# Running attention and retention steps beside weight slabs in a fused two-block transformer kernel

**Profiler page.** How to read it: one execution, slowest core, us unless ns; L and a number is a source line. 1 busy time by engine, 2 the same in 40 slices (tenths; PEclk the granted TensorE clock), 3 DMA queues, 4 the chain that set the end, 5 groups by cost and what they waited for, 6 DMA issues and landing times. The chain is left out here.

```text
span 2572.1 us, 24728 instructions
## 1 busy us (share of the span) xinstructions
PE 2303.0 (90%) x10064; PEld 1873.7 (73%) x10064; DVE 762.4 (30%) x1411; ACT 801.3 (31%) x1391; POOL 870.3 (34%) x436
## 2 busy tenths in 40 slices
PE   5999999877667999999968879999997698799998
PEld 5888888755446888887747767888785587688886
DVE  2111006955653211103244333212124342331112
ACT  3222224244334322213334222222233332323222
POOL 3444443421113344443403303444442041144441
PEclk9999999966769999999957959999997597699999
DMA  4333333300002333322202202333231031033331
GB/s 139 98 94 95 98 107 116 90 1 0 1 1 65 91 99 98 98 92 97 86 1 75 89 1 78 94 98 98 82 111 33 33 91 41 25 99 94 95 98 66
DMA packets 231536, 190.94 MB, mean 74 GB/s; under 512 B 6400, under 2 KB 192256, under 8 KB 231168
## 3 DMA queue, kind: packets, MB, share of 16 engines
q1 hardware_dynamic: 231424, 189.37, 24.3%
HBM read 187.25 MB, written 2.10 MB: 74 GB/s over the span
## 5 line engine op out<-in xcount | busy, mean ns | idle before, releaser
L510 POOL TENSOR_TENSOR w_lo<-w_raw,w_hi 128x1024 fp32r<-128x1024 f32 x326 | 787.9, 2430 | 1245.3 <-ACT w_hi L549 1244.7
L1287 PE MATMUL bank<-xt_hi,w_hi 128*128 128x512 f32 (+1 forms) x1376 | 531.3, 386 | 17.9 <-DVE xt_lo L896 14.9
L1288 PE MATMUL bank<-xt_lo,w_hi 128*128 128x512 f32 (+1 forms) x1376 | 530.3, 385 | 0.0
L1289 PE MATMUL bank<-xt_hi,w_lo 128*128 128x512 f32 (+1 forms) x1376 | 529.6, 385 | 0.0
L549 ACT ACTIVATE w_hi<-w_raw 128x1024 fp32r<-128x1024 f32 x326 | 341.5, 1056 | 454.8 <-DMA w_raw<-in_w_in 203.9
L1287 PEld LDWEIGHTS bank<-xt_hi,w_hi 128*128 128x128 f32 x1376 | 263.1, 191 | 70.5 <-DVE xt_lo L896 16.0
L1288 PEld LDWEIGHTS bank<-xt_lo,w_hi 128*128 128x128 f32 x1376 | 263.2, 191 | 50.3
L1289 PEld LDWEIGHTS bank<-xt_hi,w_lo 128*128 128x128 f32 x1376 | 263.0, 191 | 50.4
L1287 PE MATMUL bank<-w_hi,xt_hi 128*128 128x512 f32 (+1 forms) x624 | 243.6, 390 | 4.1 <-DVE xt_lo L1042 2.8
L1288 PE MATMUL bank<-w_lo,xt_hi 128*128 128x512 f32 (+1 forms) x624 | 241.9, 388 | 0.0
L1289 PE MATMUL bank<-w_hi,xt_lo 128*128 128x512 f32 (+1 forms) x624 | 241.7, 387 | 0.0
(11 more groups left out here) (210 smaller groups left out, 3150.9 us busy)
## 6 DMA issues: line engine op xcount, KB each, us to landing
w_raw<-in_w_in SPq DMA_DIRECT2D x132, 512.0 KB, 3.8
w_raw<-in_ffn_w_down SPq DMA_DIRECT2D x44, 512.0 KB, 3.6
w_raw<-in_ffn_w_gate SPq DMA_DIRECT2D x43, 512.0 KB, 3.9
w_raw<-in_ffn_w_up SPq DMA_DIRECT2D x43, 512.0 KB, 3.8
w_raw<-in_w_out SPq DMA_DIRECT2D x24, 512.0 KB, 3.6
w_raw<-in_w_branch SPq DMA_DIRECT2D x24, 512.0 KB, 3.4
w_raw<-in_w_qkv SPq DMA_DIRECT2D x16, 512.0 KB, 3.8
x_tok<-in_x SPq DMA_DIRECT2D x4, 512.0 KB, 7.4
```

The costliest lines, as they stand in the source:

```text
L510: pool.tensor_tensor(lo_slots[i], raw_slots[i], f32(hi_slots[i]), ALU.subtract).then_inc(lo_ready, 1)
L1287: pe.matmul(out_ap, ah, bh, start=first, stop=False)
L1288: pe.matmul(out_ap, ah, bl, start=False, stop=False)
L1289: return pe.matmul(out_ap, al, bh, start=False, stop=last)
```

**Timings so far.**

| | before |
|---|---|
| median of 3 runs | 2571.01 us |
| profiled execution, own time | 2573.89 us |
| profiled execution, span from first to last instruction | 2572.1 us |
| TensorE busy | 2303.0 us (90%) |
| TensorE weight loads busy | 1873.7 us (73%) |
| VectorE, ScalarE, GpSimd busy | 762.4, 801.3, 870.3 us (30%, 31%, 34%) |
| mean granted TensorE clock | 0.890 |

**Reference program.**

```python
def hybrid_layer(x, norm_g, w_in, attn_lambda, attn_subln_g, conv_w, w_branch, w_out, layer):
    h = rms_norm(x, norm_g)
    proj = h @ w_in                                   # 1024 x 8704
    (aq, ak, av, az, cx, cb, cc, cz, rq, rk, rv, rz, gates) = jnp.split(proj, split_points, axis=-1)
    a = diff_attention(aq, ak, av, lam, attn_subln_g, lam_init) * jax.nn.silu(az)   # 4 heads, 2 maps each
    c = short_conv(cx, cb, cc, conv_w) * jax.nn.silu(cz)                            # width 3, causal
    r = retention(rq, rk, rv) * jax.nn.silu(rz)                                     # 4 heads, masked decay
    g = jax.nn.sigmoid(gates).reshape(b, s, 3, 1024)
    merged = sum(g[:, :, i] * (branch_i @ w_branch[i]) for i, branch_i in enumerate((a, c, r)))
    return x + merged @ w_out
```

**Change tried.**

- In each mixing layer every attention step is followed on TensorE by one slab of the attention gate and retention projections (the order is now queries-keys-gate first, values last), and every retention step by one slab of the convolution or of the first gates. The stages that held attention or retention alone are gone.
- The four query and key pairs of the attention are transposed during the projection of the values, into buffers of their own; the two pairs of the retention after the last attention step. The first two convolution slabs run while the attention drains.
- Scores have one pair of PSUM banks (before two), and the two maps' products alternate. The merge stage uses banks 4 to 7 for its first third and then banks 0 to 3 (before it alternated between them).
- GpSimd and ScalarE prepare one slab in each step. The squares for the norms of the attention and retention outputs are taken as the outputs come. The decay table has a place of its own, over the norm gains, and is loaded early; the next norm's gain is loaded after the retention.
- SBUF is laid out anew.

The diff, cut to its core:

```diff
-    beside = {S_QKV: RING, S_FFN[1]: RING, S_LAYER0: RING, S_LAYER0 + N_LAYER: RING + 2}
+    beside = {S_QKV: RING, S_FFN[1]: RING, S_LAYER0: RING + 2, S_LAYER0 + N_LAYER: RING + 2}
...
+        turned = on("turned", [4, 4, SEQ], 0, F32R)
+        vr_hi = on("vr_hi", [NC, SEQ], 0, F32R)
+        vr_lo = on("vr_lo", [NC, SEQ], 8, F32R)
...
+        qk2 = on("qk2", [NC, D], 48)
+        az = on("az", [NC, SEQ], 48)
+        r_out = on("r_out", [NC, SEQ], 48)
+        m_lo_late = on("m_lo_late", [4, SEQ], 48, F32R)
+        rqk = on("rqk", [NC, SEQ], 56)
...
+        decay_sb = at("decay_sb", [4, SEQ], F32, gains_at)
+        gate_sb = at("gate_sb", [2, SEQ], F32, gains_at + 4 * D)
...
+        def turn_banks(t):
+
+            b = 4 + 2 * (t % 2) if t < 4 else 2 * (t % 2)
+            return bank[b][:, :], bank[b + 1][:, :]
+
+        def turned_pair(t):
+
+            i = t if t < 4 else t - 2
+            return tuple(turned[:, i, j, :] for j in range(4))
...
-                for g, c0 in enumerate((AQ, AK, AV, AZ, RQK, RV, RZ)):
+                for g, c0 in enumerate((AQ, AK, AV, AZ, RQK, RZ, RV)):
...
-                        gain(g_pre, norm_g_2[1:2, :] if l == 0 else final_norm_g_2.rearrange("(o d) -> o d", o=1),
-                             pre_in)
-                    if g == 3:
-
-                        sp.wait_ge(p2t_done, 16 * (l + 1))
-                        sp.dma_start(p2[:, :, :], decay).then_inc(decay_in, 16)
+                        sp.dma_start(decay_sb[:, :, :], decay).then_inc(decay_in, 16)
...
+                    if jj == 0:
+
+                        sp.wait_ge(r_a_done, 16 * (l + 1))
+                        gain(g_pre, norm_g_2[1:2, :] if l == 0 else final_norm_g_2.rearrange("(o d) -> o d", o=1),
+                             pre_in)
...
                     n = 16 * l + i
                     w = (i % NC + 1) * P
                     pool.wait_ge(c2_done, n + 1)
                     p = p2[:, 2 * (n % 2), 0:w]
                     pool.tensor_scalar(p, p, factor2(n % 2), 1.0, ALU.mult, ALU.mult).then_inc(pw_done, 1)
+                    lows(upto + i, upto + i + 1)
+                done = upto + 16
...
+                    highs(fill + i + 1 + LEAD)
+                    if i < 16 and c == NC - 1:
+                        dst = (az, rqk, rz, vr_hi)[h]
+                        evacuate(3 + h, lambda c: dst[:, c, :])
+                    if i == 16:
+                        act.wait_ge(w_used, conv + 1)
+                        act.activation(cc_sb[:, :], bank[4][:, :], ACT.Copy).then_inc(cc_done, 1)
...
-
-                def sub_squares():
-
+                        act.activation(o2[:, mc, cols(mh)], bank[7][:, cols(m % 2)], ACT.Copy)
+                        act.activation(sub_junk[:, m % 4, :], bank[7][:, cols(m % 2)], ACT.Square,
+                                       accum_out=sub_a[:, 4 * mc + mh:4 * mc + mh + 1]).then_inc(o2e_done, 1)
+                        act.wait_ge(o2e_done, m + 1)
...
+                    if kind == 1:
+                        dve.wait_ge(cc_done, 4 * l + t + 1)
+                        dve.wait_ge(w_used, layer_start(l) + N_PROJ_A + N_PROJ_B + i + 2)
+                        dve.tensor_tensor(u_sb[:, 2:SEQ + 2], bank[5][:, :], cc_sb[:, :], ALU.mult).then_inc(u_done, 1)
+                        dve.wait_ge(u_done, 4 * l + t + 1)
+                        if t > 0:
+                            dve.wait_ge(ch_done, 4 * l + t)
+                        link(dve.tensor_scalar(y_sb[:, :], u_sb[:, 0:SEQ], conv_w[:, t, 0:1], None, ALU.mult))
+                    if kind == 2:
...
-                s = layer_start(l)
+                start = layer_start(l)
+                fill = start + N_PROJ_A
...
                 pj = 28 * l
-                s = chunk_group(s, 3 + l)
-                for g in (1, 2):
-                    if g == 2:
-                        pe.wait_ge(pj_evac, pj + 4)
-                    s = token_group(s, bank[4 * (g % 2):4 * (g % 2) + 4])
-
-                def pair_turn2(t, qc, kc):
-                    transposes(bank[0], [qk2[:, c, qc:qc + P] for c in range(NC)])
-                    transposes(bank[1], [qk2[:, c, kc:kc + P] for c in range(NC)]).then_inc(t2_done, 1)
-
-                pe.wait_ge(rot_done, 8 * l + 4)
-                pe.wait_ge(pj_evac, pj + 12)
-                pe.wait_ge(v2lo_done, 8 * l + 4)
-                pair_turn2(6 * l, 0, 512)
...
+                def token_slab(s, q, banks, bank_free):
+
+                    ready(s)
+                    for c in range(NC):
+                        if q == 0:
+                            bank_free(c)
+                        for k in range(2):
+                            ins = three(banks[c][:, :], x_part(2 * q + k, c), slab(s, k, 2, 512),
+                                        q + k == 0, q == 3 and k == 1)
+                        if c == NC - 1:
+                            ins.then_inc(w_used, 1)
+                        elif q == 3:
+                            ins.then_inc(fl_done, 1)
+
+                def pair_turn2(t, src):
+                    qb, kb = turn_banks(t)
+                    transposes(qb, [src(c, 0) for c in range(NC)])
+                    transposes(kb, [src(c, 1) for c in range(NC)]).then_inc(t2_done, 1)
...
+                chunk_group(start, 3 + l)
+                for q in range(4):
+                    token_slab(start + 4 + q, q, bank[4:8], lambda c: None)
+                for q in range(4):
+                    token_slab(start + 8 + q, q, bank[0:4], lambda c: pe.wait_ge(pj_evac, pj + c + 1))
+                    if q == 1:
+                        pe.wait_ge(rot_done, 8 * l + 4)
+                        pair_turn2(0, qk_block(0))
+                    elif q == 2:
+                        pair_turn2(1, qk_block(1))
+                        pe.wait_ge(t2l_done, 6 * l + 1)
+                        pair_turn2(2, qk_block(2))
+                pe.wait_ge(t2l_done, 6 * l + 2)
+                pair_turn2(3, qk_block(3))
...
                 for i in range(18):
                     n = 16 * l + i
                     h, c = i // NC, i % NC
                     if i < 16:
                         w = (c + 1) * P
-                        if c == 0:
-                            pe.wait_ge(t2l_done, 6 * l + h + 1)
-                        if i >= 2:
-                            pe.wait_ge(nm2_done, n - 1)
-                        for comp in range(2):
-                            rows = slice(HD * comp, HD * comp + HD)
-                            ins = three(bank[2 + 2 * (n % 2) + comp][:, 0:w], (q2_hi[rows, cols(c)], q2_lo[rows, cols(c)]),
-                                        (k2_hi[rows, 0:w], k2_lo[rows, 0:w]), True, True)
+                        qh, ql, kh, kl = turned_pair(h)
+                        if i == 0:
+                            pe.wait_ge(t2l_done, 6 * l + 3)
+                        else:
+                            pe.wait_ge(nm2_done, n)
+                        if i == 3 * NC:
+                            pe.wait_ge(t2l_done, 6 * l + 4)
+                        for part, (a, b) in enumerate(((qh, kh), (qh, kl), (ql, kh))):
+                            for comp in range(2):
+                                rows = slice(HD * comp, HD * comp + HD)
+                                ins = pe.matmul(bank[4 + comp][:, 0:w], a[rows, cols(c)], b[rows, 0:w],
+                                                start=part == 0, stop=part == 2)
                         ins.then_inc(s2_done, 1)
-                    if c == NC - 1 and h < 3:
-                        pe.wait_ge(t2l_done, 6 * l + h + 1)
-                        pair_turn2(6 * l + h + 1, P * (h + 1), 512 + P * (h + 1))
+                        token_slab(fill + i, c, bank[0:4], filler_free(h))
+                    else:
+                        if i == 16:
+                            pe.wait_ge(nm2_done, 16 * (l + 1))
+                        feature_tile(conv + i - 16, bank[4 + i - 16][:, :])
                     if 1 <= i <= 16:
                         m = n - 1
                         pe.wait_ge(w2_done, m + 1)
-                        if i >= 2:
+                        if i == 1:
+                            pe.wait_ge(t2l_done, 6 * l + 4)
+                        else:
                             pe.wait_ge(p2l_done, m)
                         transposes(bank[6], [p2[:, 2 * (m % 2), cols(j)] for j in range(m % NC + 1)])\
                             .then_inc(p2t_done, 1)
...
                             pe.wait_ge(o2e_done, m)
                         for j in range(mc + 1):
                             ins = three(bank[7][:, cols(m % 2)], (pt2_hi[:, m % 2, cols(j)], pt2_lo[:, m % 2, cols(j)]),
-                                        (v2_hi[:, j, cols(mh)], v2_lo[:, j, cols(mh)]), j == 0, j == mc)
+                                        (va_hi[:, j, cols(mh)], va_lo[:, j, cols(mh)]), j == 0, j == mc)
                         ins.then_inc(o2_done, 1)
-
```

(217 more changed lines are left out.)

517 lines of the change are left out of this document (219 added, 298 removed).

**Predicted.** TensorE was taken to bound the mixing layers almost everywhere except four attention and retention stages; 2571 us less 249 us (386 - 137) gave 2322 us, plus about 8 us for new waits, predicted as 2330 us, range 2295 to 2395 us.

**After the run.** New time over old: 0.9042, so faster.

The changed kernel takes 2326.56 us (median of four runs, 2323.6 to 2327.71) against 2572.62 us for the kernel before on the same chip: a ratio of 0.9042, 95% interval 0.9028 to 0.9056, or 246 us less. The prediction was 2330 us.

What follows compares the result with a forecast made beforehand.

Steps and rivals of the forecast that it cites:

- some 137 us: Attention and retention stages of the mixing layers: TensorE's 259 us at about 0.53 clock become an estimated 137 us near full clock.
- 8 us for new waits: Mixed stretches: about 8 us added for first turned pairs, the single pair of score banks and the merge's first banks.
- the same sum: Four attention and retention stages: 386 us less 137 us, so 249 us removed from 2571 us, giving 2322 us.
- as reckoned (5.4): Weight slabs: sixteen take 86 us with TensorE busy throughout at a clock of 0.99, 5.4 us each.
- the single pair of score banks: Attention scores: one source of new waits, within the about 8 us added for all of them.
- The alternating products: Attention steps: alternating the two maps may give a few microseconds back.
- The other side: Mixed stretches: clock stays at half, some 480 us more, about 2800 us; chance of slower 0.04.

**Why the prediction was right.**

The prediction took the four attention and retention stages of the two mixing layers, 386 us in which TensorE was busy for 259 us at half clock, and said that beside slabs the waits vanish and the clock doubles, so that some 137 us are left; with 8 us for new waits it came to 2330 us. The kernel takes 2326.56 us instead of 2572.62 (ratio 0.9042, 95% interval 0.9028 to 0.9056).

- **Main cause.** Work that had stretches of its own, in which TensorE waited or ran at half clock, now runs beside weight slabs. The mixed stretches keep TensorE busy for 498 of 500 us at a granted clock of 1.00, and the small matmuls of the steps add about 129 us to the slabs there (500 us less 68 slabs of 5.45 us). With the slabs put back behind the attention and behind the retention, the kernel took 2462.3 us: slabs beside the steps are worth 136 of the 246 us, 92 in the attention and 42 in the retention when each was tried alone (91 and 48 by the two layers in the traces).
- **The other 108 us** are there with both stages alone again. The prediction had counted most of them in the same sum, as waits that end beside slabs, and did not tell them apart. In the first layer the lone attention took 71 us instead of 101, and the lone retention 52 instead of 81. About 11 us of this come back among slabs at full clock: the turns of six pairs and of the second branch, and the attention's last transposes and products. And TensorE's wait of 4.4 us a layer at the start of the output product, for the low part of the merged branches, is gone, which the prediction had not counted. That makes 59 - 11 + 4 = 52 of the 54 us a layer. In one retention stage TensorE's wait of 9.8 us for the norm, and its waits for turned pairs and branches, 5.1 and 4.8 us, went away. In the attention about 20 us (both layers; 17 by the whole times, 22 by the layers in the traces) came from VectorE combining a step's maps before it takes the next maxima. How the rest of the attention's part divides was not tried.
- **The early turning of the attention's pairs is a small cause.** With the second to fourth pair turned late again, and the attention alone, the whole time was 2415.2 instead of 2419.0 us, but the first block, which was the same in both, was 7.9 us shorter in that trace; the two mixing layers took 1223.2 instead of 1217.4 us, about 6 us more. The 7.6 us that TensorE had waited for turned pairs in one attention stage had suggested more.
- **Waiting and clock.** Both the end of the waits and the higher clock, on which the sum rests, are real. Five spare matmuls in most attention steps of the kernel before raised the clock there from 0.54 to 0.86 and made the kernel 35 us faster, with nothing moved. In the retention, put back alone in the changed kernel, TensorE was busy for 20.00 of 20 us at a clock of 0.50, so there the slabs gave little but clock. The two levels are 1.2 and 2.4 GHz; the Trainium skill, "TensorE: Matmul & The Clock Gate", section "What's actually happening", names these two, and this trace agrees with 0.50 and 1.00 in whole windows.
- **The size of the terms.** That the total came within 4 us is partly luck, as small errors cancel. The 137 us for the small matmuls at full clock also held some 13 us for slabs at the edges of the four stretches (57 matmuls of 0.227 us), so the steps were put at about 124 us; they took about 141, that is 129 in the mixed stretches and some 12 for turns that now stand outside them. Against this, the 8 us for new waits were too much, as in all of the two layers TensorE waits 2.3 us, and the 8.8 us of waits at the two output products went away uncounted. A slab takes 5.45 us, as reckoned (5.4). For the single pair of score banks, one of the new waits that were feared, no wait of TensorE shows at all.
- **The alternating products**, of which the prediction hoped for a few microseconds, show none: the six products of a 512-wide step take 1.65 us at half clock with the attention alone, and 1.65 us in the kernel before.
- **The other side**, that the small matmuls keep the clock at half between slabs too, did not come: the clock is 1.00 in each mixed stretch. With most of the slabs' matmuls left out of the computation (all but 4 or 1 of 24 in each slab) the time fell by only 102 us for 334 us of slab work, to 2224.8 us, and the clock in the stretch to 0.63.

**What to carry to other kernels.**

Price a stage of small dependent steps by both its idle time and its clock: half the busy time at a granted clock of 0.5 is as recoverable as the waits, if dense independent work can stand between the steps. Look around the steps as well: here 108 of 246 us came without slabs beside the steps, among them norms and turns waited for at the edges of the stages, and an engine's order. To find what each part is worth, put the parts back one at a time and then together; here 92 and 42 us alone and 136 us together showed that they add. For a difference of a few microseconds, compare the stretch that was changed and not only the whole time: here a first block that no trial touched varied by 11 us between traces and hid an effect of 6 us.

**What the runs showed of the hardware.**

- A busy share of 100% does not say that TensorE runs at full clock. In the lone retention, whose matmuls have 128 to 512 columns, it was busy for 20.00 of 20 us at 0.50; even four spare matmuls of 512 columns in each step left a window at 20.00 us busy and 0.50. Beside slabs the same matmuls ran at 1.00.
- In the changed kernel, at full clock, the products of 128 columns with the values start 0.11 us apart (1417.49, 1417.60, 1417.72, 1417.83) and slab products of 512 columns 0.227 us apart: a quarter of the columns takes half of the time. The Trainium skill, "TensorE: Matmul & The Clock Gate", section "Wait — 56ns, not 53.3ns?", has 55.6 and 215.7 ns for these two sizes at full clock; the larger agrees to some 5%, the smaller is twice as long here, and the measurement decides.
